# A hybrid gMLP and attention layer on 8 cores: a changed order of the last output sums, and of four kinds of early transfers

### Which function is being tuned?

```python
def hybrid_layer(x, pre_g, w_in, ln_g, ln_b, w_s, b_s, sinks, rel_bias, w_out, post_g):
    h = rms_norm(x, pre_g)
    proj = h @ w_in                       # (4096, 1024) @ (1024, 2816)
    a_uv, a_z, q, k, v, b_z = jnp.split(proj, splits, axis=-1)
    u, vv = jnp.split(gelu(a_uv), 2, axis=-1)
    y_a = chunked_spatial_gating(u, vv, ln_g, ln_b, w_s, b_s) * silu(a_z)
    y_b = sliding_window_sink_attention(q, k, v, sinks, rel_bias) * silu(b_z)
    y = jnp.concatenate([y_a, y_b], axis=-1) @ w_out
    return x + rms_norm(y, post_g)        # residual
```

### What does the change do?

On SyncE's queue the second x tile is left out, and the four small transfers stand behind the fourth tiles rather than the third. ScalarE's queue issues the second x tile, after its first small activation. ScalarE splits weight 4 before it copies the second bank. VectorE does `sum_y(3)` after `gain_y(2)`, and `finish(1)` before `sum_y(4)`.

```diff
             for k in range(KT):
-                if k:
+                if k > 1:
                     sp.dma_start(xt_raw[:, 1, k, :], x_tiles[k]).then_inc(xt_in[k], 16)
...
                     sp.dma_start(wq_raw[:, wq_place(k), 1, :], wq_rows[k]).then_inc(wq_in[k], 16)
-                if k == 2:
+                if k == 3:
                     for c in range(2):
                         rows = slice(BUCKETS * c, BUCKETS * c + BUCKETS)
                         sp.dma_start(onehot[rows, :], bucket_onehot).then_inc(onehot_in, 16)
...
             act.wait_ge(ones_set, 1)
             copy(root_y[:, 0:1], ones[:, 0:1].bitcast(F32))
+            act.dma_start(xt_raw[:, 1, 1, :], x_tiles[1]).then_inc(xt_in[1], 16)
             act.wait_ge(gain_in, 16)
...
             split_w(2)
             copy_p1_6(0)
+            split_w(4)
             copy_p1_6(1)
-            split_w(4)
             split_w(3)
...
             gain_y(0)
             sum_squares(1)
             gain_y(1)
-            sum_y(3)
             sum_squares(2)
             gain_y(2)
+            sum_y(3)
+            finish(1)
             sum_y(4)
-            finish(1)
             finish(3)
             finish(0)
             sum_squares(6)
```

### What does the profiler show before the change?

How to read it: one execution, slowest core, us unless ns; L and a number is a source line. 1 busy time by engine, 2 the same in 40 slices (tenths; PEclk the granted TensorE clock), 3 DMA queues, 4 the chain that set the end, 5 groups by cost and what they waited for, 6 DMA issues and landing times.

```text
span 201.3 us, 2731 instructions; the slowest of 8 cores (200.0 to 201.3 us)
## 1 busy us (share of the span) xinstructions
PE 193.1 (96%) x962; PEld 161.1 (80%) x962; DVE 166.0 (83%) x276; ACT 128.8 (64%) x235; POOL 50.2 (25%) x47
## 2 busy tenths in 40 slices
PE   7999999999999999999999999999999999999950
PEld 6788888888888888887888788878888888888840
DVE  0639959889987998798489988996999699598993
ACT  3459563828999739971999293496648756782330
POOL 1003000003930670060117982847300000000000
PEclk9999999999999999999999999999999999999995
DMA  4889799299976689999780300999500656720264
GB/s 124 220 261 324 208 311 357 73 279 301 140 117 198 148 240 103 103 105 110 176 258 16 104 0 9 238 302 298 199 0 12 199 149 184 202 90 0 79 219 124
DMA packets 18061, 33.12 MB, mean 165 GB/s; under 512 B 1456, under 2 KB 4592, under 8 KB 18048
## 3 DMA queue, kind: packets, MB, share of 16 engines
q1 hardware_dynamic: 16416, 29.80, 52.2%
q0 software_dynamic: 1344, 2.70, 11.4%
q10 hardware_dynamic: 288, 0.46, 0.6%
HBM read 30.33 MB, written 6.82 MB: 185 GB/s over the span
## 4 chain that ended last, share of the span: by engine, by line
PE 92%; DVE 4%; issue 2%; DVEq 0%; POOL 0%; POOLq 0%
PE proj_a L633 22%; PE proj_b L633 22%; PE wide L841 14%; PE wide L697 6%; PE wide L761 4%; PE pv L799 4%; PE pv L700 3%; PE proj_b L641 2%; PE proj_a L697 2%; PE wide L700 2%; PE wide L677 2%; PE wide L627 2%; PE pv L633 1%; PE pv L627 1%; PE proj_b L841 1%
## 5 line engine op out<-in xcount | busy, mean ns | idle before, releaser
L633 PE MATMUL proj_b<-ring,xt 128*128 128x512 f32 x144 | 35.5, 393 | 0.0
L633 PE MATMUL proj_a<-ring,xt 128*128 128x512 f32 x144 | 34.9, 392 | 0.0
L633 PEld LDWEIGHTS proj_a<-ring,xt 128*128 128x128 f32 x144 | 26.7, 188 | 5.4
L633 PEld LDWEIGHTS proj_b<-ring,xt 128*128 128x128 f32 x144 | 26.5, 188 | 5.3
L548 POOL TENSOR_SCALAR_AFFINE_SELECT probs_t<-probs_t 128x512 fp32r<-128x512 f32 x16 | 15.6, 993 | 36.6 <-ACT probs_t L907 33.2
L1301 DVE TENSOR_TENSOR ring<-ring_raw,ring 128x1024 fp32r<-128x1024 f32 x16 | 20.1, 1276 | 1.1 <-ACT ring L907 1.0
L907 ACT ACTIVATE ring<-ring_raw 128x1024 fp32r<-128x1024 f32 x16 | 16.1, 1048 | 0.1
L697 PE MATMUL wide<-xt,wq 128*128 128x512 f32 x54 | 15.3, 392 | 0.0
L633 PE MATMUL proj_a<-xt,ring 128*128 128x512 f32 x48 | 12.7, 396 | 0.0
L999 ACT ACTIVATE probs<-probs,row 128x128 f32<-128x128 f32 x32 | 12.4, 387 | 0.0
L841 PE MATMUL wide<-wo,factor 128*128 128x512 f32 x40 | 11.9, 391 | 0.0
(11 more groups left out here) (210 smaller groups left out, 450.5 us busy)
## 6 DMA issues: line engine op xcount, KB each, us to landing
ring_raw<-in_w_in SPq DMA_DIRECT2D x16, 512.0 KB, 7.0
wo_raw<-in_w_out SPq DMA_DIRECT2D x5, 1024.0 KB, 6.9
wq_raw<-in_w_in SPq DMA_DIRECT2D x6, 384.0 KB, 9.4
xt_raw<-in_x_turned SPq DMA_DIRECT2D x7, 320.0 KB, 8.3
w_sum<-in_w_out SPq DMA_DIRECT2D x2, 1024.0 KB, 18.1
w_sum<-in_w_out POOLq DMA_DIRECT2D x2, 1024.0 KB, 23.5
wo_raw<-w_sum SPq DMA_DIRECT2D x2, 1024.0 KB, 10.8
xs<-in_x_rows SPq DMA_DIRECT2D x2, 512.0 KB, 11.2
```

The source lines that it names most:

```text
L633: ins = pe.matmul(target, stationary(part), moving(w), start=(first and part == 0 and w == 0), stop=(last and part == 1))
```

### How long did it take before?

| | |
|---|---|
| time, median of 3 runs | 203.32 us (203.29 to 203.36) |
| profiled execution: its own time | 203.62 us |
| its span on the slowest core (cores: 200.0 to 201.3) | 201.3 us |
| TensorE matmul busy | 193.1 us (96%) |
| VectorE busy | 166.0 us (83%) |
| ScalarE busy | 128.8 us (64%) |
| granted TensorE clock, mean by core | 0.988 to 0.997 |
| last matmul ends | 194.2 us |

### What did the forecast say?

The prediction took TensorE to bound the kernel nearly to its end, with VectorE's chain of waits from 186.06 us to the last store. Sum: 203.32 + 0.79 (tail) - 0.1 (start) = 204.0 us, range 203.5 to 204.5.

### Did it help?

Run time went up by 1.5%.

| | before | after |
|---|---|---|
| time, median of 6 | 203.31 us (202.99 to 203.53) | 206.58 us |
| ratio | | 1.0149 (95%: 1.0129 to 1.0169), or 3.0 us |
| profiled execution: its time, its span | 203.62, 201.3 us | 205.11, 202.8 us |
| spans of the 8 cores in it | 200.0 to 201.3 us | 201.7 to 202.8 us |
| last matmul ends, slowest core | 194.18 us | 194.94 us |

The change is slower by 3.0 us, not by 0.7. The profiled execution is the fastest of the new kernel. In it, of the 1.62 us by which VectorE ends later, 0.76 us come ahead of the last matmul and 0.86 us behind it (VectorE ends 4.98 instead of 4.12 us after it). Four others took 206.35 to 206.75 us, and in each of them one to three cores had a span of 203.8 to 204.4 us beside 201.5 to 203.1 us on the rest.

What follows compares the result with a forecast made beforehand.

Steps and rivals of the forecast that it cites:

- The start gives 0.1 us: First microseconds: the earlier x tile can remove TensorE's wait at 11.73, 0.26 us at best; competing with first weights, 0.1 gain.
- When the tile is issued: Start of the kernel: the second x tile comes earlier; no time of issue was given.
- VectorE's order costs 0.79 us: Tail on VectorE: `finish(3)` waits 0.76 us for ScalarE's square, starting at 190.15 instead of 189.36; the rest keeps this.
- The position table behind the fourth tiles costs nothing that TensorE sees: First read at 17.68 us: the table is still in time, or costs VectorE a few tenths that TensorE doesn't see.
- ScalarE's split of weight 4 gives nothing: ScalarE's half of a weight comes earlier, but VectorE stands at `sum_y(1)` until TensorE gives it at 177.90 us: no gain.

### Why was the prediction wrong?

The main cause of the loss is the early x tile. Moved alone, it made the kernel slower by 2.7 us (ratio 1.0133, interval 1.0099 to 1.0167; single executions 205.40, 205.58 and 207.18 us against 203.5). VectorE's new order in the tail adds 1.1 us when it is moved alone. The x tile acts in two steps.

1. *Late weights.* The 320 KB tile is issued at 1.30 us on ScalarE's queue and shares the 16 DMA engines with the first weights on SyncE's queue. With the whole change, the weights' queue of core 1 moved 0.04 MB between 4 and 5 us where it had moved 0.24 MB; the first part landed at 6.31 us, where VectorE had been able to take it at 5.25, and the first product started at 6.85 instead of 5.91 us. In a variant that issued the tile only at 4.1 to 4.9 us, the first product started at 5.3 to 5.9 us again, with SyncE's queue as it was with the tile early (the tile itself was then late, and the kernel took 207.88 us). This is how the Trainium skill describes it ("DMA: Bandwidth & Descriptors", "Queues, rings and completion order"): each DMA engine takes packets in turn from the queue rows that have work. The trace agrees for these first tiles: between 4 and 5 us on that core ScalarE's queue had 62 packets and the weights' queue 52, but those of x held 2.6 KB each and those of the weights 0.8 KB. Whether the tile would also do harm if it were issued on ScalarE's queue at 2.64 us, its old moment, wasn't tried.
2. *First products at the low clock.* With the weights late, TensorE stands still between its warm-up and its first product, and on some cores about eight of the first products then run at 1.2 GHz, 0.43 instead of 0.23 us apart. In the profile with the x tile moved alone these were two cores. On core 2 the clock had been up and fell after 1.92 us of standing still (granted clock 0.50 from 8 us on); on core 1 the warm-up had been slow to its end, and the clock came up only near 10 us. Their last matmuls ended at 196.45 and 196.25 us beside at most 194.90 us on the rest, and the slowest core is the time. With three more warm-up matmuls and the weights as late, no core had slow products, and the loss shrank from 2.7 to 1.1 us. When the clock changes differs from core to core: in the kernel before, the matmuls began 0.43 us apart on all cores and came to 0.23 us between about 4 us (cores 0 and 7) and 7.2 us (cores 1 and 4). The Trainium skill ("TensorE: Matmul & The Clock Gate", "Part 1: The HAM clock gate") says that the point of transition varies because it depends on where in a free-running window the first matmul falls; the trace agrees as far as that spread goes. Why core 2 lost its clock after 1.92 us and core 0 kept it after 1.61 us, no run shows.

Point by point:

- *The start gives 0.1 us*: this step failed. The sum took away a wait of TensorE of 0.26 us at 11.73 us in the kernel before, and that did go. But it named the competition with the first weights and gave it no price of its own, only 0.16 us taken off the gain. These weights are the very transfer that TensorE starts on: on the slowest core the warm-up ended at 5.83 and the product began at 5.87 us, so there was no slack. With the whole change the first product came 0.98 us later on the slowest core, and 0.76 us of that reached the last matmul. Measured for the tile alone: a loss of 2.7 us in place of a gain of 0.1. Roughly 1.1 us of it is the later start and 1.6 us the slow products; no term of the sum had the clock at all.
- *When the tile is issued*: the prediction only said "earlier". Read from the program, it would stand behind an activation that ended at 2.7 us, close to the 2.64 us of before. The trace has 1.30 us: the issue doesn't wait for the activation.
- *VectorE's order costs 0.79 us, since `finish(3)` now waits for ScalarE's square, and what follows keeps it*: right. The two waits for ScalarE's squares came out at 0.79 us each, where one of 0.81 us for TensorE had stood, and VectorE's end moved by 0.86 us against the last matmul, with the whole change as with VectorE's order alone. The order alone took 204.23 and 204.29 us, 1.1 us more (0.6 to 1.6).
- *The position table behind the fourth tiles costs nothing that TensorE sees*: right; moved alone, it gave a ratio of 1.0006 (0.9994 to 1.0018).
- *ScalarE's split of weight 4 gives nothing*: the traces bear it out, as VectorE still stood waiting for TensorE at the next sum, now for 2.03 instead of 0.30 us. It wasn't tried alone.

The parts add up to 3.8 us (2.7 and 1.1) where the whole has 3.0; the intervals are wide enough for that, and 207.18 us, the highest of the three values with the x tile alone, has no explanation. That the slower executions of the whole change (206.35 to 206.75 us) have cores with slow first products is inferred: its one profile is the execution of 205.11 us, without such a core, and the late cores of the others are as late as those seen with the x tile alone. In three of the four, a core with a span of 204.1 to 204.4 us has a mean clock of 0.978 to 0.980; others as late don't show it, but neither did core 1 with the x tile alone (0.989), whose first products were 0.43 us apart.

### What carries over to other kernels?

What a second queue brings forward is taken from what the first one is carrying: before a transfer is moved, look which one the waiting engine starts on, and whether it has slack. At the start of a kernel the warm-up should reach to the first data of the latest core, and until the clock is up, or a short wait can be paid twice, in time and in clock; longer than that, it delays the first product itself. In a list of sums, squares and finishes, an independent piece belongs between a sum and the step that needs another engine's answer to it.

### What did the runs show of the hardware?

- A transfer in ScalarE's list can be issued before an activation that stands ahead of it: issue at 1.30 us, while the table load (1.24 to 2.52 us) ran, and activation at 2.53 us.
- A transfer of 320 KB issued on ScalarE's queue at 4.88 us, while SyncE's queue was deep, landed 8.99 us later; issued at 0.81 us on the same core, a tile of the same size took 3.97 us. On core 7 the DMA table shows none of its packets before 9 us, and from 9 to 14 us it has 144 packets beside 615 of SyncE's queue. So turns between the queues don't show from the issue on. Why the start was so late was left open.
- TensorE's clock fell (granted clock 0.50, products 0.43 us apart) after a standstill of only 1.92 us that followed a warm-up which had reached the high clock.
- The granted clock of the record stood at 1.00 during the first microseconds of the warm-up on all eight cores, and on one core up to 10 us, while matmuls of 512 columns followed each other every 0.43 us. The distance between matmuls is the surer sign of the low clock.
